# Linear attention's history: token-major blocks from on-chip transposes instead of a second load

## What was changed

For every history tile a new `turn_x(i)` on TensorE transposes the tile's eight 128x128 pieces of x (in the feature-major buffer already) into one PSUM bank, between the key projection and the second moment product. A new `turn_x(i)` on ScalarE, its last work of the tile, copies the bank to the token-major buffer. The twelve loads of xk and the input itself are gone. `moment` waits for the copy instead of the load, the next load of xg waits for the transposes instead of the key projection, and the ring of six PSUM banks serves one more user per tile.

```diff
@@ -242,7 +242,7 @@
-    wdil_d = di("wdil", (3, 3, 128, 4096)); wlr_d = di("wlr", (128, 1024)); xk_d = di("xk", (12, 128, 4096)); wk_d = di("wk", (128, 4096)); wq_d = di("wq", (128, 4096))
+    wdil_d = di("wdil", (3, 3, 128, 4096)); wlr_d = di("wlr", (128, 1024)); wk_d = di("wk", (128, 4096)); wq_d = di("wq", (128, 4096))
@@ -1031,18 +1031,12 @@
 
             def x_load(c):
                 if c in (12, 14):
-                    pool.wait_ge(FULL, ("k", last_tile(c // 2 + 4)))
+                    pool.wait_ge(FULL, ("tx", last_tile(c // 2 + 4)))
                 elif c in (13, 15):
                     pool.wait_ge(FULL, ("M", (c + 7) // 2, 7))
                 elif c >= 2:
-                    pool.wait_ge(FULL, ("k", last_tile(c - 2)))
+                    pool.wait_ge(FULL, ("tx", last_tile(c - 2)))
                 q.dma_start(out=xT[:, xbuf(c)], in_=xg_d[11 - c if c < 12 else c].rearrange("p (k t) -> p k t", k=8)).then_inc(*xg_in[xbuf(c)].tick(("x", c), 16))
-
-            def t_load(c):
-                if c >= 2:
-                    pool.wait_ge(FULL, ("M", c - 2, 7))
-                q.dma_start(out=flat(xT[:, tbuf(c)]), in_=xk_d[11 - c]).then_inc(*xg_in[tbuf(c)].tick(("t", c), 16))
-
 
             def run_sum(i):
 
@@ -1060,11 +1054,10 @@
                 q.tensor_tensor(RH[i % 2][:, 1, :], Rs, RH[i % 2][:, 0, :], op=ALU.subtract).then_inc(*rsum_ok.tick(i))
 
             pool.wait_ge(FULL, last_step(CHUNKS[15]))
-            x_load(1); t_load(0)
+            x_load(1)
             pool.wait_ge(rope_ok, LASTC.last("k", "q"))
             q.dma_start(out=flat(wv[:]), in_=wv_d).then_inc(*gwv_in.tick(0, 16))
             q.dma_start(out=flat(wq[:]), in_=wq_d).then_inc(*gwq_in.tick(0, 16))
-            t_load(1)
             over_att(pool)
             run_sum(0)
             pool.wait_ge(wgk_ok, 0)
@@ -1083,8 +1076,6 @@
                     x_load(m + 2 if i < 46 else 14)
                     if i == 46:
                         x_load(13)
-                    elif m >= 1:
-                        t_load(m + 1)
                 if i == F0:
                     x_load(15)
                 if i == F0 + 2:
@@ -1312,9 +1303,15 @@
                         ins = t_.matmul(ps[:, e * 256:(e + 1) * 256], kh_of(i)[:, h * 128:(h + 1) * 128], vb[:, i % 2, h * 256:(h + 1) * 256], start=True, stop=True)
                     ins.then_inc(*PS.full(("kv", i, hp)))
 
+            def turn_x(i):
+                ps = PS.take(pe, ("tx", i), PRH).bitcast(BF16)
+                for k in range(8):
+                    ins = t_.transpose(ps[:, k * 128:(k + 1) * 128], x_of(i, k), idb[:])
+                ins.then_inc(*PS.full(("tx", i)))
+
             def moment(c, j):
 
-                pe.wait_ge(DONE, ("k", last_tile(c))); pe.wait_ge(xg_in[tbuf(c)], ("t", c))
+                pe.wait_ge(DONE, ("k", last_tile(c))); pe.wait_ge(DONE, ("tx", last_tile(c)))
                 rows_ = xT[:, tbuf(c)].rearrange("p k t -> p (k t)")
                 ps = PS.take(pe, ("M", c, j), PRH if c < 11 else PR)
                 own = tiles_of(c)
@@ -1388,6 +1385,7 @@
                         unit_scores(pe, UNIT_AT[i], PR)
                     if i:
                         k_proj(i)
+                    turn_x(i)
                     if c >= 0:
                         moment(c, 2 * n + 1)
                 elif i == F0:
@@ -1515,6 +1513,13 @@
                     act.wait_ge(FULL, ("M", 10, 7))
                 a.copy(qkT_of(i), PS[key].bitcast(BF16).rearrange("p (k t) -> p k t", k=8)).then_inc(*PS.done(key))
 
+            def turn_x(i):
+                key, c, p = ("tx", i), gate_block(i), gate_part(i)
+                act.wait_ge(FULL, key)
+                if c >= 2:
+                    act.wait_ge(FULL, ("M", c - 2, 7))
+                a.copy(xT[:, tbuf(c)].rearrange("p k t -> p (k t)")[:, p * 1024:(p + 1) * 1024], PS[key].bitcast(BF16)).then_inc(*PS.done(key))
+
             def moment_high(j):
                 act.wait_ge(DONE, ("M", 11, j))
                 if j == 0:
@@ -2656,7 +2662,6 @@
         m["xb"] = cols(np.concatenate([xs, xh[HALO + few]], 0))
         m["tabb"] = _rope(np.concatenate([SEQ + np.arange(128) % 8, q * OWN + few])).reshape(128, -1)
         m["xg"] = c_(xh.reshape(16, 512, 8, 128).transpose(0, 3, 2, 1)).reshape(16, 128, 4096)
-        m["xk"] = c_(xh[0:HALO].reshape(12, 4, 128, D).transpose(0, 2, 1, 3)).reshape(12, 128, 4096)
         m["xr"] = np.concatenate([xh[HALO:], xs, xh[HALO - 2:HALO]], 0)
         m["mask"], m["pmask"] = _masks(q)
         m["flag"] = np.full((128, 1), 1.0 if q >= 1 else 0.0, np.float32)
```

## What the kernel has to compute

```python
def gla_recurrence(q, k, v, logd, s0):
    ...
    def step(S, inp):
        qb, kb, vb, gb = inp
        b = jnp.cumsum(gb, axis=2)
        ...
        o = jnp.einsum('bhtk,bhkv->bhtv', qb * jnp.exp(b), S) + jnp.einsum('bhts,bhsv->bhtv', A, vb)
        b_last = b[:, :, -1, :]
        S = jnp.exp(b_last)[..., None] * S + jnp.einsum(
            'bhsk,bhsv->bhkv', kb * jnp.exp(b_last[:, :, None, :] - b), vb)
        return S, o
...
    h = x @ w_in
    gq, gk, gv, gg, g_lr, dq, dk, dv, gate_a, gate_b = jnp.split(h, SPLIT_AT, axis=-1)
    logd = jax.nn.log_sigmoid((g_lr @ w_gk_b + b_gk).astype(jnp.float32)) / GLA_NORMALIZER
```

## The kernel as it stood

| what | value |
|---|---|
| time, median of 3 runs | 2114.07 us (lowest 2112.98) |
| the profiled execution's own time | 2116.39 us |
| its span, slowest core (all cores) | 2115.4 us (2095.3 to 2115.4) |
| busy share of the span: TensorE, VectorE, ScalarE, GpSimd | 90%, 62%, 44%, 19% |
| moved by DMA in the span | 231.99 MB |
| history: first and last moment product issued | 555.4 and 876.5 us |
| busy in 560 to 840 us: TensorE | 242.8 of 280 us |
| DMA share in the seven 40 us slices of 560 to 840 us | 0.76, 0.54, 0.69, 0.96, 0.92, 0.75, 0.93 |
| granted TensorE clock in the same slices | 0.96, 0.96, 0.92, 0.96, 0.91, 1.00, 0.93 |

### One profiled run, no edit

One profiled execution on the slowest core, in us unless ns is written; L12 is line 12 of the kernel. 1 busy time (PEld: TensorE's weight loads), 2 busy tenths in 40 slices (PEclk: granted clock), 3 DMA queues, 4 the chain that ended last, 5 costly groups with the idle time before them and its releaser, 6 DMA issues.

```text
span 2115.4 us, 44284 instructions; the slowest of 8 cores (2095.3 to 2115.4 us)
## 1 busy us (share of the span) xinstructions
PE 1894.3 (90%) x15786; PEld 1051.5 (50%) x16003; DVE 1319.2 (62%) x2294; ACT 922.1 (44%) x1755; POOL 402.6 (19%) x407
## 2 busy tenths in 40 slices
PE   5899898987788988889999999998899999999994
PEld 3566665665344443455555545544444444444442
DVE  3678687787455655566664333359666666567887
ACT  1344333333443444356654322327755556334434
POOL 1000001000544655011111000004200000033332
PEclk9999999999799999999999999999999999999997
DMA  9776824623767979846666364456344122422221
GB/s 162 119 157 137 148 64 76 113 44 55 136 117 162 205 168 194 153 77 130 131 131 112 72 131 96 96 137 220 121 86 83 31 41 35 109 64 75 74 64 62
DMA packets 77865, 231.99 MB, mean 110 GB/s; under 512 B 9042, under 2 KB 38610, under 8 KB 67284
## 3 DMA queue, kind: packets, MB, share of 16 engines
q0 software_dynamic: 41984, 149.80, 41.7%
q1 hardware_dynamic: 35668, 79.35, 11.4%
HBM read 339.21 MB, written 39.70 MB: 179 GB/s over the span
## 4 chain that ended last, share of the span: by engine, by line
PE 61%; DVE 13%; DMA 10%; issue 9%; ACT 5%; POOL 2%; DVEq 0%; ACTq 0%; POOLq 0%; SPq 0%
PE ps L2195 15%; PE ps L1877 10%; PE ps L539 7%; DMA sb_xr<-kb 7%; PE ps L1233 6%; PE ps L546 5%; DVE sb_rtmp L829 3%; PE ps L1323 3%; PE ps L2345 2%; PE ps L1439 2%; PE ps L2025 1%; DMA kvv<-sb_stV 1%; DVE sb_st L2069 1%; DMA sb_xa<-xa 1%; PE ps L1227 1%
## 5 line engine op out<-in xcount | busy, mean ns | idle before, releaser
L2195 PE MATMUL ps<-sb_xT,sb_r 128*128 128x512 bf16 x1250 | 276.3, 379 | 1.6
L539 PE MATMUL ps<-sb_xa,sb_aw 128*128 128x256 bf16 (+1 forms) x1952 | 223.6, 272 | 30.7 <-DMA sb_xa<-xa 23.6
L539 PEld LDWEIGHTS ps<-sb_xa,sb_aw 128*128 128x128 bf16 x1952 | 184.0, 99 | 70.0 <-issue 38.0
L2195 PEld LDWEIGHTS ps<-sb_xT,sb_r 128*128 128x128 bf16 x1280 | 124.2, 98 | 146.5
L829 DVE TENSOR_TENSOR sb_rtmp<-ps,sb_tab 128x1024 f32<-128x1024 f32 (+1 forms) x106 | 124.2, 1171 | 62.0 <-PE ps L539 57.0
L773 ACT ACTIVATE sb_P<-ps 128x1024 bf16<-128x1024 f32 x96 | 92.9, 1019 | 128.8 <-PE ps L557 128.8
L546 PE MATMUL ps<-sb_aw,sb_xa 128*128 128x512 bf16 x498 | 124.0, 390 | 16.5 <-DVE sb_rtmp L829 10.7
L2272 DVE SCALAR_TENSOR_TENSOR sb_cacc<-sb_aext,sb_cw,sb_cacc 128x512 f32<-128x512 f32 x88 | 66.1, 752 | 101.4 <-ACT sb_cacc L2242 101.2
L1877 PE MATMUL ps<-sb_xT,sb_wm 128*128 128x512 bf16 x487 | 117.4, 380 | 4.9 <-issue 3.5
L1233 PE MATMUL ps<-sb_r,sb_xT 128*128 128x512 bf16 x481 | 120.4, 393 | 1.3 <-issue 0.7
L1323 PE MATMUL ps<-sb_khatH,sb_xT 128*128 128x512 bf16 x374 | 97.7, 385 | 9.3 <-DVE sb_khatH L1665 2.4
(11 more groups left out here) (377 smaller groups left out, 3875.7 us busy)
## 6 DMA issues: line engine op xcount, KB each, us to landing
sb_xT<-xg POOLq DMA_DIRECT2D x16, 1024.0 KB, 10.5
sb_xT<-xk POOLq DMA_DIRECT2D x12, 1024.0 KB, 16.6
sb_kvA<-ka POOLq DMA_DIRECT2D x11, 1024.0 KB, 10.0
sb_kvA<-va POOLq DMA_DIRECT2D x11, 1024.0 KB, 15.2
sb_xa<-xa POOLq DMA_DIRECT2D x10, 1024.0 KB, 15.0
sb_xr<-kb POOLq DMA_DIRECT2D x16, 640.0 KB, 17.2
sb_xr<-vb POOLq DMA_DIRECT2D x16, 640.0 KB, 19.9
sb_r<-wu POOLq DMA_DIRECT2D x20, 512.0 KB, 5.2
```

The costliest lines, as they stand in the source:

```text
L539: ins = t_.matmul(ps[:, a * 256:a * 256 + n], w[0][:, k, (2 * qd + a) * 128:(2 * qd + a + 1) * 128], src(k), start=k == 0, stop=k == 7)
L2195: ins = t_.matmul(ps[:, 0:n], WU(f)[:, k, col:col + 128], xcols(k, c)[:, 0:n], start=k == 0, stop=k == 7)
```

## Expected

The prediction took TensorE to bound the history: 21.5 us of transposes + 3 of copy waits - 17.8 of load waits = +6.7 us, cut to about +5 for overlap with VectorE waits, giving 2119 us, range 2106 to 2135 us.

## Measured

New time over old: 1.0119, so slower.

| what | before | after |
|---|---|---|
| time, median | 2115.03 us | 2138.99 us (2138.02 to 2141.82, 4 runs) |
| ratio after to before, 95% interval | | 1.0119 (1.0099 to 1.0139) |
| span of the profiled execution, by core | 2095.3 to 2115.4 us | 2118.2 to 2138.6 us |
| the same, mean of the eight cores | 2104.4 us | 2128.6 us |
| moved by DMA | 231.99 MB | 219.46 MB |

The kernel became 24 us, 1.2%, slower, and all of it lies in the history: on core 4 it takes 341.3 us instead of 321.1, and in the mean of the eight cores 24.8 us longer. From one execution of a kernel to the next this mean still moves by about 2 us.

The account below looks back on a forecast made before the run.

Parts of the forecast that it names:

- TensorE sets the pace, and the transposes lie on its path for 21.5 us: History: TensorE busy 242.8 of 280 us; eight transposes hold it 0.44 us a tile, 47 tiles, some 21.5 us at granted clock.
- ScalarE has room for the copies: History, ScalarE: it gains 47 copies of about 1.02 us each and has room for them.
- Only the last copy of a block is awaited, 0.25 us in each of 11 blocks, 3 us: History block ends: copy takes 1.02 us plus a semaphore, against about 1.08 us of other TensorE work; 3 us added.
- The cached keys land 5 to 7 us earlier, and the loads give back 17.8 us: History loads: with 1 MB less ahead, each kb load lands 5 to 7 us earlier, returning nearly all 17.8 us of waits.
- The sum: History terms together: 21.5 + 3 - 17.8 = +6.7 us, lowered to about +5 us, 2119 us.
- A little of the added work falls where TensorE waits for VectorE anyway: History: added work partly overlaps TensorE's waits for VectorE, so about +5 us is expected where the terms sum to +6.7.
- The way to the other side: Transposes mostly fill TensorE's idle gaps and lighter DMA also speeds later unit loads: near 2106 us; no separate chance given.

## Afterwards

### Why the prediction was right or wrong

The main cause of the slowdown is an order on ScalarE that nobody waited for before. The new copy waits for TensorE's transposes late in each tile. In 16 of the 47 history tiles the cast of a decode state (float32 to bf16) stands right behind that copy, and TensorE needs it about 1 us after the transposes. TensorE waits 1.33 us each time, 21.5 us in all. With the cast put ahead of the copy, and nothing else changed, the kernel took 2119.96 us instead of 2138.99, level with the kernel before (ratio 1.0009). The transposes cost about as much again, 20.5 us, and the loads that were given up return about 18 us. These sizes are of the history, from its first to its last moment product, in the mean of the eight cores; it grew from 316.9 to 341.7 us.

- **Direction and time.** The forecast was slightly slower, 2119 us, in 2106 to 2135 us. It is slower, but by 24.0 us and not 5: 2138.99 us lies above the range. Within 2% was right.
- **TensorE sets the pace, and the transposes lie on its path for 21.5 us.** Right. With one transpose a tile instead of eight TensorE was busy for 17.9 us less and the history was 17.5 us shorter, so all eight cost 20.5 us. The 0.44 us of eight transposes, taken from another stage, held here too.
- **ScalarE has room for the copies.** This is the step that failed. The room was there: in the history ScalarE was idle for 69.8 us just ahead of the copies. But it could not be used, since a wait for TensorE had been put ahead of work that TensorE needs. The forecast asked only who waits for the copy. It did not ask what stands behind the copy, and so it had no term for the 21.5 us. In the trace the cast starts at 674.31 us, as the copy that began at 673.41 us ends, with no idle time between; where the cast was put ahead of the copy, it started at 664.63 us at such a place, before the first transpose at 665.49. The Trainium skill has the rule in "PSUM — Partial Sum Buffer", section "Engine vs sequencer instructions": "ScalarE/VectorE/GpSimdE queues are strict FIFO." The trace agrees.
- **Only the last copy of a block is awaited, 0.25 us in each of 11 blocks, 3 us.** The sum was right, 3.0 us, but in 7 waits of up to 1.1 us rather than 11 even ones, so its closeness is in part luck.
- **The cached keys land 5 to 7 us earlier, and the loads give back 17.8 us.** The way was right and the step too small: on core 4 the cached keys landed 12.7 us after their issue instead of 22.6 (medians), and the waits for them went. That the sum fits is luck. The forecast read 17.8 us of waits from the slowest core; the mean of the eight was 14.7. With ten of the twelve loads left out of the kernel before and nothing put in their place, the history became 18.0 us shorter (the mean span 17.8 us, over all executions 20.0), though the waits for transfers fell by only 12.7 us. TensorE's busy time for the same instructions fell by 6.0 us, which the granted clock explains: it rose from 0.95 to 0.98. After a stop of 6.10 us for the cached keys the kernel before had a granted clock of 0.63 for 4.6 us, and such stops are nearly gone.
- **The sum.** From the history: 20.5 for the transposes + 21.3 for the cast + 3.0 of waits for the copy - 18.0 for the loads = +26.8 us; measured +24.8. Without the cast's term it is +5.5, close to the +6.7 that the forecast had added up. The terms were measured one at a time and overlap a little.
- **A little of the added work falls where TensorE waits for VectorE anyway.** Borne out: in the history these waits fell from 19.2 to 16.4 us in the mean of the cores.
- **The way to the other side** was that transposes fill gaps in which TensorE is idle anyway. The run with one transpose a tile speaks against it: their time came off nearly in full.

Not tried: whether the 3.0 us of waits for the copy go if the copy is moved, and what the kernel gains if both are put right. That the transposes are one more user of the ring of PSUM banks was not tried by itself either; the terms above leave no time for it.

### What to carry to other kernels

When work is given to an engine that looks free, look at two things: who waits for the new instruction, and what stands behind it in the engine's program. An instruction that waits late should come after all work that is ready early and that the bottleneck engine needs; here that order was worth 19 us in the median (21 us in the mean span over all executions). And a load traded for work on the bottleneck engine gains only what the load costs that engine. Here this was about 18 us, against 20.5 us of transposes and 3.0 us of waits for the copy: even in the good order the two kernels came out level (ratio 1.0009, interval 0.9991 to 1.0026).

### What the runs showed of the hardware

A wait of TensorE can cost more than its length. In the kernel before, one of 6.10 us was followed by 4.60 us at a granted clock of 0.63, 1.7 us lost on top (4.60 x 0.37, an estimate). A wait of 1.33 us for the cast, in the kernel after, was followed by 4.50 us at 1.00 (the first row below). Where a wait of 1.69 us for VectorE came soon behind such a wait, TensorE was busy for only 1.20 of 4.00 us, and the next 4.00 us ran at 0.66 (second and third row; window, length, busy us of TensorE, weight loads, VectorE, ScalarE, GpSimd, then the granted clock, DMA share, GB/s):

```profile
675.50:680.00 4.50, 4.49 (x25) 2.40 (x26) 3.20 (x9) 2.23 (x4) 0.97 (x1) 1.00 0.23 89
708.00:712.00 4.00, 1.20 (x9) 0.88 (x10) 2.60 (x8) 0.97 (x2) 0.00 (x0) 0.91 0.00 0
712.00:716.00 4.00, 4.00 (x13) 1.52 (x13) 1.74 (x3) 2.26 (x4) 1.27 (x1) 0.66 0.53 192
```

And a wait put in takes time from those behind it. With the cast made to wait in the kernel before, loads and all, TensorE waited 22.2 us for it, but the mean span grew by only 13.4 us (over all executions 11.3), since the waits for transfers shrank by 8.6.
